# A decoder layer on eight cores: seams between stages, a group of sums on GpSimd, and a bias added by TensorE

## The chip, the cores and the metric

The kernel runs on all 8 cores of one Trainium2 chip, the same program on each. Every core takes one prompt sequence (2048 tokens) and 16 of the 128 sample sequences (8 tokens each), 2176 rows in all, and goes through the whole layer with them: the cores exchange nothing. The metric is the device time of the slowest core in microseconds (us), the median of several executions.

## The reference

One decoder layer of width 1024, cut to what matters:

```python
mod = silu(c) @ w_ada + b_ada            # six chunks of 1024: shift, scale, gate for both halves
h = rms_norm(x, g1) * (1 + scale_m) + shift_m
z = h @ w_in                             # [s5_u 512 | gm_u 512 | gm_v 512 | gate_a 1024 | gate_b 1024]
y5, h_re, h_im = s5_scan(s5_u, ...)      # 32 groups, 64 complex states each, h[t] = A h[t-1] + B u[t], y = Re(C h) + D u
za = gelu(y5) @ w_s5_glu + b_s5_glu
y_a = za[..., :1024] * sigmoid(za[..., 1024:])
yg, v_rows = gmlp_gate(gelu(gm_u), gelu(gm_v), ...)   # 128 x 128 causal mixing in chunks, 8 heads
y_b = yg @ w_gm_out
x = x + gate_m * ((sigmoid(g_a) * y_a + sigmoid(g_b) * y_b) @ w_out)
h2 = rms_norm(x, g2) * (1 + scale_f) + shift_f
up = h2 @ w_up                           # 5632 columns, then a causal convolution of width 3 along t
x = x + gate_f * ((gelu(gate) * val) @ w_down)
y = rms_norm(x, final_g)
```

Outputs beside y are the last scan states, the last two up-projected rows of each sequence (the convolution's new state) and the sample rows of v.

## The kernel before

There are five stages, each a block with its own program for every engine, and a barrier of all engines between two of them.

**Front** (`stage_front`, 0 to 167 us in the profile). It normalizes and transposes x into hT (channels on partitions), 512 tokens at a time: `turn(b)` on TensorE multiplies x tiles with diagonals of 1/rms that VectorE's `diag(t)` makes, and `evict(b)` on ScalarE (even k) and on VectorE (odd k) applies the modulation. `proj(b)` makes the scan's input uT. In the gaps the constants of the scan are built: `wp_group(sg)` on VectorE makes powers of A times B in WP, `la_kc(i)` on TensorE turns them into LA and multiplies them into KC, and `lc_group(jg)` on VectorE makes the output matrices LC (four groups, for positions 2jg and 2jg + 1 of a chunk of 8 tokens). A group is four multiplies of 128x512 and four sums of 64x512; `evict(b, quarter, group)` puts a quarter of one between two evictions. The rotation tables (sines and cosines of the scan's angles, in four quarters) are computed by `table_angle(qq)` on VectorE and `table(qq)` on ScalarE and written to a scratch in memory by SyncE. GpSimd issues the w_ada loads and adds b_ada to the first four modulation rows (`row(j)` on TensorE, 8 matmuls each).

**Scan** (`stage_s5`, 167 to 274 us). VectorE runs eight iterations n over two pairs of groups each: P and Q are products of the states' input, in PSUM, with the two tables; M is their rotation, a scan over 256 chunks gives G, the same products again give the states HS for the output. `la(n)` on TensorE makes that PSUM input; `y(q)` sums `y_inner` (KC) and `y_outer` (LC times HS) for a quarter of the channels; ScalarE applies the GELU. Between them TensorE makes modulation chunks 4 to 7 (`mod(j)`); GpSimd adds their bias, for 4 and 5 also adds 1 and multiplies by g2, and writes them out. SyncE loads the tables of iteration n into one of two buffers E.

**Mix** (`stage_mix`, to 568 us): the gMLP branch and the merge. The change doesn't touch it.

**Out** (`stage_out`, to 649 us): 17 tiles of output projection, residual and norm; each tile's rows are transposed two steps later into hT (L1657).

**ConvFFN** (`stage_ffn`). TensorE works through `units`. ("up", part, i, w) is a chunk of 128 up-projected columns (w = g or v: 1024 tokens, 16 matmuls of 512 columns; s: the sample rows), 22 chunks in part 0 and in part 1; ("down", t) is a tile of the down-projection, 8 after part 0 and 9 after part 1; ("tail", b) transposes 8 chunks of the last rows for the new convolution state. Unit u uses the PSUM quarter u % 4 and waits for the release of unit u - 4 by VectorE (`s_free`). GpSimd multiplies gelu(gate) with val (`mult`, `mult_s`) and issues the w_up and w_down loads. At the stage's start it also prepares the old convolution state in pastT (five operations, the past taps).

## Time and profile before

| what | value |
|---|---|
| median of the runs (3) | 1161.84 us (1161.52 to 1317.27) |
| the profiled execution | 1164.58 us, span of its slowest core 1163.0 us |
| spans of the 8 cores | 1146.6 to 1163.0 us |
| TensorE busy / VectorE / ScalarE / GpSimd | 90% / 66% / 43% / 26% of the span |
| bytes moved by DMA on a core | 120.23 MB, mean 103 GB/s |

The profile is of one execution, on its slowest core. Busy time is the time in which an engine executes, matmuls with modelled ends, so a busy TensorE need not be at its peak. The granted clock (PEclk) is the share of TensorE's full clock, 2.4 GHz, that the chip granted: 0.5 is 1.2 GHz. In a timeline a row has a start, a duration, an engine, a line of the kernel, an operation with its tiles and shapes, how many instructions are merged, and in brackets how long the engine was idle before it and what ended that. PE is TensorE, PEld its weight loads, DVE VectorE, ACT ScalarE, POOL GpSimd; SPq and POOLq are queues of DMA issues.

### The profile page before, as it was taken

To read this page: it belongs to the slowest core of one execution; us is meant where nothing else is said; L and a number is where in the kernel's file an instruction comes from. 1 tells how busy PE (TensorE), PEld (TensorE's weight loads), DVE (VectorE), ACT (ScalarE), POOL (GpSimd) and SP (SyncE) were. 2 spreads that over 40 slices of the span, in tenths; PEclk is the share of its full clock that TensorE was granted. 3 is DMA by queue.
4 is the path that set the end of the run, shared out by engine and by line. 5 is a ranking of instruction groups with operands and counts; after the bars stand their busy time and mean duration, and the time that the engine had idled before them with its cause. 6 is when DMAs were issued, how large, how long until landed. Compare 5 with 4: busy or idle time off the path is not lost. (4 is left out here: it accounts for less than half of the span.)

```text
span 1163.0 us, 18966 instructions; the slowest of 8 cores (1146.6 to 1163.0 us)
## 1 busy us (share of the span) xinstructions
PE 1048.0 (90%) x6544; PEld 558.9 (48%) x6544; DVE 764.0 (66%) x1228; ACT 498.0 (43%) x729; POOL 301.5 (26%) x271
## 2 busy tenths in 40 slices
PE   2499936888999989999999799999999999997996
PEld 2486623445655535444444344444444554554443
DVE  6767759994556635555599577777324999996322
ACT  2635532554344435544355444455113555551111
POOL 4011102214100111210000355554224445441322
PEclk9889965678999989999999799999999999998998
DMA  9876257937200244572399399995124455520232
GB/s 151 197 151 149 39 187 146 188 75 83 61 2 2 32 42 69 76 138 65 138 244 253 110 130 131 131 132 74 73 103 128 61 72 73 74 37 27 91 109 91
DMA packets 133803, 120.23 MB, mean 103 GB/s; under 512 B 35620, under 2 KB 117316, under 8 KB 133676
## 3 DMA queue, kind: packets, MB, share of 16 engines
q0 software_dynamic: 102576, 52.47, 35.6%
q1 hardware_dynamic: 31132, 66.53, 17.5%
q8 instruction: 54, 0.88, 0.3%
q14 instruction: 41, 0.34, 0.1%
HBM read 147.28 MB, written 23.61 MB: 147 GB/s over the span
## 5 line engine op out<-in xcount | busy, mean ns | idle before, releaser
L1892 PE MATMUL pp<-hT,gy_region 128*128 128x512 bf16 (+1 forms) x1408 | 310.4, 381 | 1.6 <-PEq L1611 1.6
L1892 PEld LDWEIGHTS pp<-hT,gy_region 128*128 128x128 bf16 x1408 | 136.6, 98 | 166.3 <-issue 5.6
L1904 PE MATMUL pp<-wdn,aT 128*128 128x512 bf16 x748 | 163.5, 382 | 2.3 <-DVEq L2078 2.3
L1795 POOL TENSOR_TENSOR aT<-Cg,Cv 128x1024 bf16<-128x1024 f32 (+1 forms) x44 | 103.4, 2350 | 121.8 <-DVE Cv L2002 65.8
L1904 PEld LDWEIGHTS pp<-wdn,aT 128*128 128x128 bf16 x748 | 73.5, 98 | 91.6 <-issue 4.8
L1956 ACT ACTIVATE junk<-x1t 128x1024 bf16<-128x1024 f32 x17 | 18.0, 1057 | 148.0 <-POOL x1t L1807 148.0
L1929 ACT ACTIVATE Cv<-pp,bcv,wc 128x1024 f32<-128x1024 f32 (+1 forms) x44 | 53.0, 1205 | 64.8 <-PE pp L1892 64.8
L1807 POOL TENSOR_TENSOR x1t<-x1t,yt 128x512 f32<-128x512 f32 x34 | 43.0, 1265 | 133.1 <-DVE yt L2045 133.0
L1929 ACT ACTIVATE Cg<-pp,bcv,wc 128x1024 f32<-128x1024 f32 (+1 forms) x44 | 53.0, 1205 | 52.6 <-PE pp L1892 52.6
L1549 DVE SCALAR_TENSOR_TENSOR tB<-tB,tZ 128x512 f32<-128x512 f32 (+1 forms) x40 | 24.4, 611 | 77.8 <-ACT tZ L1435 77.5
L1367 PE MATMUL pp<-hT,wga 128*128 128x512 bf16 (+1 forms) x320 | 67.0, 353 | 3.8 <-DMA wyb<-w_gm_out 3.8
L1382 PE MATMUL pp<-hT,wgb 128*128 128x512 bf16 (+1 forms) x320 | 65.4, 347 | 0.0
L2045 DVE TENSOR_TENSOR yt<-pp,gf_bc 128x512 f32<-128x512 f32 x34 | 23.4, 688 | 57.2 <-PE pp L1904 54.2
L1648 PE MATMUL pp<-wo_gated,mergedT 128*128 128x512 bf16 x256 | 57.5, 379 | 1.6 <-PEq L1250 1.6
L1186 POOL DMA_DIRECT2D gy_region<-w_up x22 | 20.5, 933 | 127.0 <-DVE xtB L1690 92.1
L908 PE MATMUL pp<-uT,LA 32*128 32x272 bf16 x256 | 26.9, 389 | 25.1 <-DVE fin_s L1089 13.3
L1945 ACT ACTIVATE Cg<-Cg 128x1024 f32<-128x1024 f32 (+1 forms) x44 | 46.2, 1051 | 7.0 <-DVE Cg L2008 6.2
L1367 PEld LDWEIGHTS pp<-hT,wga 128*128 128x128 bf16 x320 | 29.1, 99 | 35.0 <-issue 5.6
L1999 DVE SCALAR_TENSOR_TENSOR Cg<-pp,wc,Cg 128x1023 f32<-128x1023 f32 x22 | 28.2, 1283 | 26.3 <-ACT Cg L1929 26.3
L1431 ACT ACTIVATE tA<-pp 128x512 f32<-128x512 f32 (+1 forms) x40 | 21.4, 534 | 55.5 <-PE pp L1367 55.5
L1382 PEld LDWEIGHTS pp<-hT,wgb 128*128 128x128 bf16 x320 | 29.0, 98 | 30.2
L2050 DVE RECIPROCAL rs_all<-rs_all 128x1 f32<-128x1 f32 x17 | 2.8, 164 | 57.2 <-ACT rs_all L1958 57.2
(335 smaller groups left out, 1899.5 us busy)
## 6 DMA issues: line engine op xcount, KB each, us to landing
gy_region<-w_up POOLq DMA_DIRECT2D x44, 512.0 KB, 7.6
xt<-x SPq DMA_DIRECT2D x17, 512.0 KB, 11.1
x1t<-x_scratch SPq DMA_DIRECT2D x17, 512.0 KB, 3.4
y<-x1t SPq DMA_DIRECT2D x17, 512.0 KB, 2.6
wad<-w_ada POOLq DMA_DIRECT2D x8, 1024.0 KB, 14.5
wdn<-w_down POOLq DMA_DIRECT2D x8, 704.0 KB, 8.6
xtB<-x SPq DMA_DIRECT2D x9, 512.0 KB, 7.0
x_scratch<-xtB SPq DMA_DIRECT2D x9, 512.0 KB, 8.3
```

What stands on the lines that cost most here:

```text
L908: ins = e.matmul(pb[2 * ri + par][:, 0:NCH], LA[rows, q, s_, ri, :], uT[rows, q, s_, :], start=(s_ == 0), stop=(s_ == 7), tile_position=(3 ...
L1367: ins = e.matmul(pb[0][:, 0:tn], wga[r][:, k, :], hT[:, k, t0:t0 + tn], start=(k == 0), stop=(k == 7))
L1382: ins = e.matmul(pb[1][:, 0:tn], wgb[r][:, k, :], hT[:, k, t0:t0 + tn], start=(k == 0), stop=(k == 7))
L1549: e.scalar_tensor_tensor(bb[:, 0:tn], bb[:, 0:tn], 1.0, z[:, 0:tn], ALU.add, ALU.mult).then_inc(s_br, 1)
L1648: ins = e.matmul(pb[2 * (t % 2) + h], mergedT[:, k, t * 128:(t + 1) * 128], w[:, k, h * 512:(h + 1) * 512], start=(k == 0), stop=(k == 7))
L1795: e.tensor_tensor(aT[:, i, 0:m], Cg[n % 2][:, 0:m], Cv[n % 2][:, 0:m], ALU.mult).then_inc(s_at, 1)
L1807: e.tensor_tensor(x1t[m % 2][:, sl], x1t[m % 2][:, sl], yt[:, sl], ALU.add).then_inc(s_yr, 1)
L1892: ins = e.matmul(ps[:, c0:c0 + n_], W[:, k, half, :], h2T[:, k, t0 + c0:t0 + c0 + n_], start=(k == 0), stop=(k == 7))
L1904: ins = e.matmul(ps[:, h * 512:(h + 1) * 512], aT[:, kc, loc:loc + 128], wdn[:, kc, h * 512:(h + 1) * 512], start=(kc == 0), stop=(kc == 21))
L1929: e.activation(C[:, 0:m], pp[at[un] % 4][:, halo:halo + m], AF.Identity, bias=bcv[:, c:c + 1], scale=wc[:, c, 2:3]).then_inc(s_tap, 1)
L1945: e.activation(Cg[n % 2][:, 0:m], Cg[n % 2][:, 0:m], AF.Gelu_apprx_tanh).then_inc(s_ge, 1)
L1999: e.scalar_tensor_tensor(C[:, 1:NA], ps[:, 0:NA - 1], wc[:, c, 1:2], C[:, 1:NA], ALU.mult, ALU.add).then_inc(s_t1, 1)
```

## The change

Front and scan. The rotation table's first quarter stays in SBUF (K.E0, shared by both stages), is not written to the scratch and not loaded again. The matmuls of `la(0)` are issued at the end of the front. VectorE's order changes: `lc_group(0)` goes before `kc(1)`, `wp_group(2)` in quarters into `evict(0)`, and LC group 3 goes to GpSimd (`lc_last`, with scratch in hT) ahead of the bias load for row 0. The scan's P, Q, M and G change places from one iteration to the next, and the wait for the states of iteration n stands behind P and Q of n + 1. The bias of chunks 4 to 7 is loaded as one row and added by a ninth matmul with a row of ones (for chunks 4 and 5 with two rows, the second gives the 1), in fp32; GpSimd keeps only the multiply by g2.

Out and ConvFFN. The past taps go to the start of the output stage, still on GpSimd. The first two up units are issued in the output stage, in steps 17 and 18, each ahead of the transposes of that step. Four of six tail units go behind up chunks 11, 13, 17 and 19 of part 1, and the PSUM quarter of unit u is (u + 3) % 4.

```diff
@@ -101,7 +101,7 @@
-        E = [mk("E%d" % i, [128, 1024]) for i in range(2)]
+        E = [K.E0[:, i, :] for i in range(2)]
...
@@ -172,12 +173,12 @@
-                for qq in range(4):
+                for qq in range(1, 4):
                     for ti in range(2):
                         e.wait_ge(s_ts, 2 * qq + ti + 1)
                         e.dma_start(out=K.scr_tab[:, ti, qq * 4:(qq + 1) * 4, :], in_=EB[qq][ti][:].rearrange("p (a c) -> p a c", c=256)).then_inc(s_to[ti], 16)
-                e.wait_ge(s_to[0], 64)
-                e.wait_ge(s_to[1], 64)
+                e.wait_ge(s_to[0], 48)
+                e.wait_ge(s_to[1], 48)
 
             @block.gpsimd
...
@@ -194,6 +195,22 @@
+                def lc_last():
+                    lv = [hT[:, 2 * i:2 * i + 2, 1536:2048].bitcast(F32).rearrange("p s (a b) -> p s a b", a=16) for i in range(4)]
+                    e.wait_ge(s_lcz, 1)
+                    e.wait_ge(s_CT, 10)
+                    e.wait_ge(s_wc, 4)
+                    e.wait_ge(s_ap, 1)
+                    for i, (A_, C_) in enumerate(((APr, CTr), (APi, CTi), (APr, nCTi), (APi, CTr))):
+                        e.tensor_tensor(lv[i], p2(A_, 7), w2(C_[:]), ALU.mult).then_inc(s_lc, 1)
+                    for ri in range(2):
+                        for gi in range(2):
+                            sl = slice(gi * 64, (gi + 1) * 64)
+                            e.wait_ge(s_lc, 4)
+                            if ri or gi:
+                                e.wait_ge(s_lcd, 2 * ri + gi)
+                            e.tensor_tensor(K.LC[sl, 6:8, ri, :, gi * 16:(gi + 1) * 16], lv[2 * ri][sl], lv[2 * ri + 1][sl], ALU.subtract).then_inc(s_lcd, 1)
                 e.wait_ge(s_mps, 3)
...
@@ -204,7 +221,10 @@
+                    if j == 0:
+                        lc_last()
+                    e.wait_ge(s_lcd, 4)
...
@@ -353,6 +373,15 @@
+                e.wait_ge(s_ua, 17)
+                e.wait_ge(s_la, 8)
+                e.wait_ge(s_kc, 12)
+                for ri in range(2):
+                    for s_ in range(8):
+                        for i in range(2):
+                            rows = slice(32 * i, 32 * i + 32)
+                            e.matmul(pb[2 * ri + i][:, 0:NCH], K.LA[rows, 0, s_, ri, :], uT[rows, 0, s_, :],
+                                     start=(s_ == 0), stop=(s_ == 7), tile_position=(32 * i, 0))
...
@@ -704,8 +746,8 @@
+                lc_group(0)
                 kc(1)
-                wp_group(2)
                 modulation()
...
@@ -730,7 +772,7 @@
-                evict(0, lc_quarter, 0)
+                evict(0, wp_quarter, 2)
...
@@ -754,7 +796,6 @@
-                lc_group(3)
...
@@ -780,18 +821,19 @@
-        bada = [rows[64:81, i * 512:(i + 1) * 512] for i in range(2)]
+        bias = [rows[32:34, i * 512:(i + 1) * 512] for i in range(2)]
...
-        P, Q, M, G = (mk("%s_pair" % nm, [128, 2, 512]) for nm in "PQMG")
+        E = [K.E0[:, :, i * 512:(i + 1) * 512] for i in range(2)]
+        PQMG = [mk("pair%d" % i, [128, 2, 512]) for i in range(4)]
         wGM = K.wGM
...
@@ -816,12 +858,10 @@
                     e.dma_start(out=pst, in_=K.scv[:, b * 1408:(b + 1) * 1408]).then_inc(s_past, 16)
-                tables(0)
...
@@ -858,27 +898,21 @@
-                        e.wait_ge(s_mrow, i - 1)
-                    e.dma_start(out=bada[i % 2], in_=K.bada.rearrange("(o n) -> o n", o=1)[:, c0:c0 + 512].to_broadcast([17, 512])).then_inc(s_ba[i % 2], 16)
+                        e.wait_ge(s_mps, i - 1)
+                    e.dma_start(out=bias[i % 2][0:1, :], in_=K.bada.rearrange("(o n) -> o n", o=1)[:, c0:c0 + 512]).then_inc(s_ba[i % 2], 16)
 
                 def row(j):
                     i = j - 4
                     m = mrow[i % 2]
                     e.wait_ge(s_mev, i + 1)
-                    e.wait_ge(s_ba[i % 2], 16 * (i // 2 + 1))
                     if j in (4, 5):
                         e.wait_ge(s_g2, 16)
-                        e.tensor_tensor(m, m, bada[i % 2], ALU.add).then_inc(s_mst, 1)
-                        e.wait_ge(s_mst, 2 * i + 1)
-                        e.tensor_scalar(m, m, 1.0, 1.0, ALU.add, ALU.mult).then_inc(s_mst, 1)
-                        e.wait_ge(s_mst, 2 * i + 2)
                         e.tensor_tensor(m, m, g2r[:, i * 512:(i + 1) * 512], ALU.mult).then_inc(s_mrow, 1)
-                    else:
-                        e.tensor_tensor(m, m, bada[i % 2], ALU.add).then_inc(s_mrow, 1)
-                    e.wait_ge(s_mrow, i + 1)
+                        e.wait_ge(s_mrow, i + 1)
                     c0 = 2048 + j * 512
                     e.dma_start(out=K.modrow[:, c0:c0 + 512], in_=m).then_inc(s_mo[i % 2], 16)
-                e.wait_ge(s_tab[0], 16)
+                e.memset(rows[32:34, 0:1041], 1.0).then_inc(s_ones, 1)
+                e.wait_ge(s_ones, 1)
                 load(4)
                 load(5)
...
@@ -915,8 +948,10 @@
-                        ins = e.matmul(pb[6][64:81, :], K.cT[:, k, :], wad[:, k, :], start=(k == 0), stop=(k == 7), tile_position=(0, 64))
-                    ins.then_inc(s_mps, 1)
+                        e.matmul(pb[6][64:81, :], K.cT[:, k, :], wad[:, k, :], start=(k == 0), stop=False, tile_position=(0, 64))
+                    r = 2 if j in (4, 5) else 1
+                    e.wait_ge(s_ba[i % 2], 16 * (i // 2 + 1))
+                    e.matmul(pb[6][64:81, :], ones[0:r, :], bias[i % 2][0:r, :], start=False, stop=True, tile_position=(32, 64)).then_inc(s_mps, 1)
...
@@ -1077,10 +1111,11 @@
-                    e.wait_ge(s_tab[n % 2], 16 * (n // 2 + 1))
-                    e.wait_ge(s_sps, n + 1)
+                    P, Q, M, G = PQMG if n % 2 == 0 else PQMG[2:] + PQMG[:2]
+                    if n >= 2:
+                        e.wait_ge(s_tab[n % 2], 16 * (n // 2))
                     if n:
-                        e.wait_ge(s_v, n_v)
...
@@ -1088,6 +1123,9 @@
+                    if n:
+                        e.wait_ge(s_HS, 2 * n)
+                        e.wait_ge(s_fp, 2 * n)
                     m0 = done(e.tensor_tensor(M[:, 0, :], P[:, 0, :], Q[:, 1, :], ALU.add))
                     m1 = done(e.tensor_tensor(M[:, 1, :], P[:, 1, :], Q[:, 0, :], ALU.subtract))
...
@@ -1111,9 +1149,6 @@
-                    if n < 7:
-                        e.wait_ge(s_HS, 2 * n + 2)
-                        e.wait_ge(s_fp, 2 * n + 2)
...
@@ -1630,7 +1667,17 @@
-
+                tmp = yg[:, 0:704].rearrange("p (c n) -> p c n", n=16)
+                p0, p1 = K.pastT[:, :, 1:17, 0], K.pastT[:, :, 1:17, 1]
+                w0 = K.wc[:, :, 0:1].to_broadcast([128, 44, 16])
+                w1 = K.wc[:, :, 1:2].to_broadcast([128, 44, 16])
+                e.memset(K.pastT[:, :, 0, :], 0.0).then_inc(K.s_fpast, 1)
+                e.tensor_tensor(tmp, p0, w0, ALU.mult).then_inc(K.s_fpast, 1)
+                e.wait_ge(K.s_fpast, 2)
+                e.tensor_tensor(p0, p1, w1, ALU.mult).then_inc(K.s_fpast, 1)
+                e.wait_ge(K.s_fpast, 3)
+                e.tensor_tensor(p0, p0, tmp, ALU.add).then_inc(K.s_fpast, 1)
+                e.tensor_tensor(p1, p1, w0, ALU.mult).then_inc(K.s_fpast, 1)
                 for n in range(K.NW):
...
@@ -1649,6 +1696,17 @@
+                    if step > NT - 1:
+                        half = step - NT
+                        if half == 0:
+                            e.wait_ge(s_ev, 8)
+                            e.wait_ge(K.s_wu[0], 32)
+                        else:
+                            e.wait_ge(s_gx, 2)
+                        for c0 in (0, 512):
+                            for k in range(8):
+                                ins = e.matmul(pp[3 - 3 * half][:, c0:c0 + 512], K.wu[0][:, k, half, 0:128], hT[:, k, c0:c0 + 512], start=(k == 0), stop=(k == 7))
+                        ins.then_inc(K.s_fps, 1)
                     if t >= 0:
...
@@ -1689,6 +1747,7 @@
+                                e.wait_ge(K.s_fpast, 5)
...
@@ -1762,8 +1821,11 @@
-        UP_B = [("up", 1, i, w) for i in range(1, 22) for w in "gvs"]
-        units = (UP_A + UP_B0 + [("down", t) for t in range(8)] + UP_B + [("tail", b) for b in range(6)] +
+        TAIL_AFTER = {11: 0, 13: 3, 17: 1, 19: 4}
+        TAILS = [0, 3, 1, 4, 2, 5]
+        TAIL_NEEDS = {0: 7, 3: 9, 1: 15, 4: 17, 2: 21, 5: 21}
+        UP_B = [un for i in range(1, 22) for un in [("up", 1, i, w) for w in "gvs"] + ([("tail", TAIL_AFTER[i])] if i in TAIL_AFTER else [])]
+        units = (UP_A + UP_B0 + [("down", t) for t in range(8)] + UP_B + [("tail", b) for b in TAILS[4:]] +
...
@@ -1870,7 +1922,9 @@
-                    ps = pp[u % 4]
+                    if u < 2:
+                        continue
+                    ps = pp[(u + 3) % 4]
                     if u >= 4:
...
@@ -1906,8 +1960,7 @@
-                        if b == 0:
-                            e.wait_ge(s_free, at[("up", 1, 21, "s")] + 1)
+                        e.wait_ge(s_free, at[("up", 1, TAIL_NEEDS[b], "s")] + 1)
```

What is cut: semaphores' names, the waits that go with the moved parts, the splitting of `wp_group` into quarters, the index (u + 3) % 4 in the readers of PSUM, the order of the tail rows' stores, and `tail_rows(b)` on VectorE, which holds the two copies of a tail block as before.

## Rows read from the trace of the kernel before

**Rows 1.** The page: first line, two groups (busy us, mean ns), a load.
```profile
span 1163.0 us, 18966 instructions; the slowest of 8 cores (1146.6 to 1163.0 us)
...
L1795 POOL TENSOR_TENSOR aT<-Cg,Cv 128x1024 bf16<-128x1024 f32 (+1 forms) x44 | 103.4, 2350 | 121.8 <-DVE Cv L2002 65.8
...
L1807 POOL TENSOR_TENSOR x1t<-x1t,yt 128x512 f32<-128x512 f32 x34 | 43.0, 1265 | 133.1 <-DVE yt L2045 133.0
...
wad<-w_ada POOLq DMA_DIRECT2D x8, 1024.0 KB, 14.5
```

**Rows 2.** By stretch: length, busy PE, PEld, DVE, ACT, POOL, clock, DMA share, GB/s.
```profile
649.00:656.00 7.00, 6.79 (x19) 2.55 (x20) 0.06 (x1) 0.18 (x1) 6.17 (x5) 0.57 0.81 215
664.00:811.00 147.00, 147.00 (x684) 66.62 (x683) 109.51 (x86) 70.54 (x63) 80.13 (x52) 1.00 0.92 117
888.00:1053.00 165.00, 164.99 (x1009) 84.37 (x1006) 154.44 (x245) 94.79 (x127) 76.93 (x61) 1.00 0.48 68
```

**Rows 3.** Timeline of TensorE, front and scan.
```profile
69.80 1.09 PE L243 MATMUL pp<-ident,gy_region 128*128 128x128 f32 x8
...
94.23 2.62 PE L333 MATMUL pp<-wad,cT 128*17 128x512 bf16 x8 [2.16 <-DMA wad<-w_ada]
...
219.78 0.65 PE L960 MATMUL pp<-HS,LC 128*32 128x272 bf16 x8 [1.37 <-DVE HS L1111]
...
242.76 0.65 PE L960 MATMUL pp<-HS,LC 128*32 128x272 bf16 x8 [0.93 <-DVE HS L1111]
...
265.43 1.58 PE L960 MATMUL pp<-HS,LC 128*32 128x272 bf16 x48
```

**Rows 4.** Timeline of all engines, 150 to 175 us.
```profile
160.19 2.29 ACT L403 ACTIVATE xt<-xt,nhalf 128x1024 f32<-128x1024 f32 x2 [2.57 <-DVE xt L603]
...
166.98 3.81 PE L908 MATMUL pp<-uT,LA 32*128 32x272 bf16 x32 [11.81 <-PEq L46]
...
174.27 1.22 DVE L1084 TENSOR_TENSOR P_pair<-pp,E 128x1024 f32<-128x1024 f32 x1 [7.14 <-DMA E<-scr_tab]
```

**Rows 5.** Timeline of all engines, 44 to 60 us.
```profile
50.99 0.69 DVE L559 TENSOR_TENSOR KC<-pp,bm 128x512 bf16<-128x512 f32 x1 [5.71 <-PE pp L250]
...
51.86 0.95 PE L233 MATMUL pp<-cT,wad 128*128 128x17 bf16 x32 [0.18 <-DMA wad<-w_ada]
...
54.00 2.90 DVE L545 TENSOR_TENSOR gy_region<-wvt 64x512 f32<-64x512 f32 x4
...
54.23 0.55 POOL L207 DMA_DIRECT2D bada_row<-b_ada  x1
...
58.40 1.95 PE L290 MATMUL pp<-dg,xt 128*128 128x128 f32 x7 [5.59 <-DVE dg L635]
```

**Rows 6.** Timelines of VectorE and of GpSimd, front and scan.
```profile
70.10 1.39 DVE L585 TENSOR_TENSOR LC<-wvt 64x512 bf16<-64x512 f32 x2
...
216.32 1.76 POOL L871 TENSOR_TENSOR st_mod_rows<-st_mod_rows 17x512 f32<-17x512 f32 x1
...
217.13 1.49 DVE L1110 TENSOR_TENSOR HS<-P_pair,Q_pair 128x510 bf16<-128x510 f32 x1 [0.17 <-DVE Q_pair L1101]
...
230.04 0.69 DVE L1110 TENSOR_TENSOR HS<-P_pair,Q_pair 128x510 bf16<-128x510 f32 x1 [0.24 <-DVE Q_pair L1101]
```

**Rows 7.** Timeline of all engines, 637 to 650 us.
```profile
637.91 0.61 PE L1657 MATMUL pp<-identb,hrB 128*128 128x128 bf16 x8
...
643.64 1.01 PE L1657 MATMUL pp<-identb,hrB 128*128 128x128 bf16 x8 [5.12 <-DVE hrB L1712]
...
646.64 1.01 PE L1657 MATMUL pp<-identb,hrB 128*128 128x128 bf16 x8 [1.99 <-DVE hrB L1712]
```

**Rows 8.** Timeline of all engines, 1047 to 1068 us.
```profile
1057.61 6.20 PE L1912 MATMUL pp<-ident,tail 128*34 128x128 f32 x40 [4.62 <-DVE tail L2026]
...
1059.30 0.47 POOL L1799 TENSOR_TENSOR aT<-Sg,Sv 128x134 bf16<-128x134 f32 x1 [0.71 <-ACT Sg L1949]
...
1066.86 1.60 PE L1904 MATMUL pp<-wdn,aT 128*128 128x512 bf16 x6 [2.26 <-DVEq L2078]
```

## Prediction of the time

> **What bounds the kernel now.** I read the page first for its own span and for the price of the helper operations [rows 1]. Then I read the busy time by stage [rows 2]. In both stretches of the ConvFFN's up-projection TensorE is busy to the last tenth and VectorE is busy 154.44 of 165 us in the second one: the reader is to see that only TensorE's own work can be shortened there, and that VectorE has little room beside it. So the change must earn its time where TensorE stands still, at the seams between the stages. The third view is the timeline at the seam from the front stage to the scan [rows 4]: TensorE is idle 11.81 us, VectorE then another 7.14 us for a table. The fourth is TensorE's order of time through front and scan [rows 3], the fifth the middle of the front [rows 5], the sixth VectorE's own order of time beside GpSimd's [rows 6]. The last two are the seam into the ConvFFN [rows 7] and the end of its up-projection [rows 8].
>
> **Front to scan: 9.8 us.** ScalarE's last pair of table sines waited 2.57 us for VectorE [rows 4]. VectorE was late because LC group 3 stood ahead of the last table angle. Without it the last sines follow the pair before, 2.57 us earlier. From their end in the trace, 160.19 + 2.29 = 162.48, to the first instruction of the scan, 166.98, lie 4.5 us of table store and barrier. They stay, since tables 1 to 3 are still written out (the store of table 0 was long done). So the scan starts at about 164.4. There VectorE no longer waits for la(0), which runs in TensorE's idle 11.81 us and costs 3.81 us there, so nothing, nor for table 0, which stays in K.E0. Its first multiply moves from 174.27 to 164.5. The two table loads leave SyncE's queue, so g2, past and the gMLP constants behind them come earlier. GpSimd no longer waits for the first table: its first w_ada load is issued some 9 us earlier, after one memset. The load takes 14.5 us to land [rows 1], about what la(1) and la(2) need before mod(4), so I cost it at nothing; if it lands late, mod(4) and the first y sum move with it, by up to 2 us.
>
> **Middle of the front: -1.5 us.** VectorE waited 5.71 us before kc(1) [rows 5]. LC group 0 is eight operations like the WP group behind kc(1), which took from 50.99 + 0.69 = 51.7 to 54.00 + 2.90 = 56.9, 5.2 us: it fits the hole. The modulation then needs only mod(3), which ends at 51.86 + 0.95 = 52.8, and the first turn could start near 54.3, not at 58.40, so 4.1 us earlier. Two things take that back. First, WP group 2 now goes into the gaps of evict(0), and its last quarter comes after the last eviction. The LC quarter in that place ran at 70.10 for 1.39 us [rows 6], yet la_kc(2), which needs that quarter now, started at 69.80 without a wait [rows 3]. Of the 4.1 us at most 4.1 - (71.5 - 69.8) = 2.4 are left. Second, GpSimd does LC group 3 from 54.23 on [rows 5]: eight operations, four of 512 elements at 1.27 us like L1807, four that write bf16 at 1.2 us (half of L1795's 2.35 us for 1024) [rows 1], so 10 us, to about 65 to 67. Rows 6 show what this does: VectorE's HS operation, on two SBUF operands, took 1.49 us while GpSimd added, and 0.69 us when it did not. The four diagonals and the eight WP operations lie in that stretch, and up to six of them wait 0.8 us each, 4.8 us, partly in VectorE's own gaps. Between +2.4 us (all hidden) and -4 us (2.4 less 4.8, and 1.6 for a TensorE left idle at 1.2 GHz) I take -1.5, nearer the lower end, since the WP quarters sit directly before la_kc(2). Behind la_kc(2) the front is TensorE work in order, so the loss stays. The Trainium skill, SBUF — State Buffer, section "SBUF: two separate sides", calls the port pair of VectorE and GpSimd an exclusive lock that holds for a whole instruction, and Perfetto Trace Analysis, "Optimizing Scalar/DVE Operations", warns that moving work between the two might not help. The trace agrees (1.49 against 0.69 us). By that rule all of the 10 us would be taken from VectorE's operations on two SBUF operands, and this item would be at its lower end.
>
> **Scan: 0.** The bias goes from GpSimd to TensorE. Removed are two operations for each of chunks 4 and 5 and one for each of 6 and 7; a multiply by g2 stays. In rows 6 one such operation cost a VectorE operation 0.8 us; six are worth about 4 us. Moving the wait for HS behind the next P and Q saves a short wait in seven iterations, of the size of the 0.17 and 0.24 us that L1110 waits in rows 6, so some 2 us. But TensorE is next. From y(1) to y(2) it took 242.76 - 219.78 = 23.0 us, of which only the 0.93 us at the end were a wait for HS, and from y(2) to y(3) 22.7 us with no such wait at all [rows 3]. The 6 us of VectorE are therefore worth the waits for HS, 1.37 + 0.93 = 2.3 us. Against them stand four fp32 matmuls of 512 columns. Eight fp32 transposes of 128 columns took 1.09 us [rows 3], so one of 512 takes 0.55 us, or 1.1 at the half clock: 2.2 to 4.4 us for four. I take 0, with 5 us gained (TensorE's waits and a faster clock) and 3 us lost as the ends.
>
> **Scan to ConvFFN, over the output stage: 8.5 us.** Two up units, 32 matmuls of 512 columns, leave the ConvFFN's start. There they were dear: in the first 7 us 19 matmuls were done at a granted clock of 0.57 [rows 2], so 14 at 1.2 GHz (0.43 us) and 18 at 2.4 GHz (0.215 us, 684 in 147 us), 9.9 us. In the new place TensorE was idle 5.12 us before the second last transposes and 1.99 us before the last [rows 7]. The first unit, 3.45 us, ends at 642, before the transposes at 643.64: nothing. The second runs from 644.2 to 647.7, and the last transposes, which started at 646.64, wait 1.0 us for it, 0.4 of which their higher clock gives back. 9.9 - 0.6 = 9.3 us. If the short idle stretches drop TensorE to 1.2 GHz, the second unit takes 3.4 us more and the ConvFFN starts with 3 us lost again: 2.9 us. I take 8.5. The past taps, five GpSimd operations, move to the start of the output stage: hidden there under TensorE's first three tiles, and without that cover they would cost their 6 us. The w_up load for chunks 4 and 5 is issued after the first product and must land some 10 us later, within 1 us of need.
>
> **Tail rows: 1.5 us.** Down tile 8 started at 1066.86, the up-projection had ended at 1057.61 - 4.62 = 1053.0 [rows 8]. With two tail blocks left it waits for the sample product, done at 1059.30 + 0.47 = 1059.8, and for 12 transposes, so to 1060.3: 6.5 us. The four blocks moved forward cost TensorE 1.09 us each, 4.4 us, and VectorE two copies each; with VectorE as busy as it is [rows 2], up to 1.5 us a block, 6 us. That leaves 0.5 to 2.5 us.
>
> **The sum** is 9.8 - 1.5 + 0 + 8.5 + 1.5 = 18.3 us. The profiled execution's 1164.58 us (span 1163.0) would become 1146.3; its time lies 2.7 us above the median of the runs, 1161.84, which becomes 1143.5.
>
> **The rivals.**
> *All parts pay in full* (0.22): the scan's TensorE warms up and VectorE's 5 us come through, the front gives 2, the seam 9.3, the tail 2: 1161.84 - 9.8 - 2 - 5 - 9.3 - 2 = 1133.7. For it: the la matmuls of the scan's start took 3.81 us for 32 [rows 4], at the half clock. Against it: TensorE's 22.7 us a quarter without a wait [rows 3].
> *The seam runs cold* (0.13): the gain there is 2.9, sum 12.7, 1149. For it: the transposes in rows 7 took 1.01 us where warm ones took 0.61. The Trainium skill, TensorE: Matmul & The Clock Gate, "Part 4: PE-mode transpose", says transposes don't count as busy time for the clock. By that the seam between the two units would look idle, which would give this rival's time.
> *The change doesn't move the scan's start* (0.05): the table stores or the barrier hold it, as something other than the last sine was last. The 2.6 us are lost, and the w_ada load is late by 5 more: 18.3 - 7.6 = 10.7, 1151.
> *GpSimd's LC group is the new bound* (0.05), the case on the other side. In chunk 0 it now stands before the bias load, the add and the next w_ada load, and row(1) waited 2.16 us for that load already at 94.23 [rows 3]. At 1.25 us an operation it ends by 67 and the load of the bias lands before it is needed. It decides from about 1.7 us an operation on. At 5 us each (four-dimensional operands and the lock together) it ends 28 us later, and row(1) and all behind it come over 20 us late: 1143.5 + 22 = 1165, slower than before.
> The forecast has 0.55.
>
> **Chances.** From 1143.5 the forecast's own ends are 1139 and 1149. To leave out no more than 2 in 10, the range reaches from 1136, most of the full-pay case, to 1152, over the cold seam. A change within 2% (23 us) is about what a measurement of this kernel can't tell from none. Faster by more, below 1138.6, is most of the full-pay case and a corner of the forecast: 0.23. Slower by more, above 1185, needs GpSimd twice as slow as in its rival: 0.02. Within: 0.75.
>
> **What the profile of the changed kernel would show.** The scan's first P multiply near 164 to 167, right behind the stage's start, with no wait for a table. la(1) about 3 us behind it. In the scan, TensorE without a wait for HS between y(1) and y(3), and 9 matmuls a chunk. Before it, la_kc(2) at 70 to 73 behind a wait for WP, and VectorE operations of over 1 us beside the eight of GpSimd. At the seam, a granted clock near 1.0 over both units and at the ConvFFN's start, and its third unit 9 us earlier. Down tile 8 some 8 us after the last up unit. The prediction is wrong if the scan's quarters (y(1) to y(2), y(2) to y(3)) fall to 20 us (VectorE was the bound after all), if la_kc(2) is not late, if up units in the seam take 6.9 us, or if TensorE waits in the ConvFFN for w_up.

## The result: 12 us faster, six less than forecast

The changed kernel takes 1150.2 us (median of 20 runs) where the kernel before takes 1162.1 us beside it. The ratio is 0.9896, with a 95% interval of 0.988 to 0.9912: 12.1 us (10 to 14), about 1%, and so within the 2% that count as the same. The forecast was 1143.5 us in a range from 1136 to 1152. The range holds the time; the gain was put at 18.3 us and is 12.1.

In the profiled execution of the changed kernel two cores, 2 and 3, ran at a lower clock and took longer, so I read core 1, the core of rows 1 to 8, and means over cores 0, 1 and 4 to 7. The view of all cores:

```profile
core 1: 1142.6 us, clock 0.958
...
core 3: 1165.7 us, clock 0.927
```

**Front, middle.** The timeline of all engines of core 1, 46 to 76 us (start, length, engine, line, operation, in brackets the idle time before and what ended it), answers to rows 5:

```profile
54.88 4.41 DVE L674 TENSOR_SCALAR dg<-ident,rs_all 128x128 f32<-128x128 f32 x1
55.10 1.07 POOL L206 TENSOR_TENSOR hT<-APr,CTr 128x512 f32<-128x512 f32 x1
...
58.15 1.05 POOL L206 TENSOR_TENSOR hT<-APi,CTr 128x512 f32<-128x512 f32 x1
...
59.34 5.49 POOL L213 TENSOR_TENSOR LC<-hT 64x512 bf16<-64x512 f32 x4
...
59.44 0.77 PE L310 MATMUL pp<-dg,xt 128*128 128x128 f32 x2 [5.77 <-DVE dg L674]
59.47 1.22 DVE L674 TENSOR_SCALAR dg<-ident,rs_all 128x128 f32<-128x128 f32 x1
...
63.64 8.38 PE L310 MATMUL pp<-dg,xt 128*128 128x128 f32 x58 [0.64 <-DVE dg L674]
...
73.06 1.09 PE L263 MATMUL pp<-ident,gy_region 128*128 128x128 f32 x8
```

The first diagonal of turn(0) takes 4.41 us and ends with GpSimd's fourth product; the next three take 1.22, 1.23 and 1.22 us, beside its four subtractions. Without company such a diagonal takes 0.29 us. That is 4.12 + 3 x 0.93 = 6.9 us on the path: turn(0) starts at 59.44 instead of 58.40 [rows 5], its last matmuls at 63.64, and la_kc(2) at 73.06 instead of 69.80 [rows 3]. In the means turn(0) starts at 59.5 instead of 57.8, and la_kc(2) at 73.4 instead of 68.7.

**Front to scan, and scan.** TensorE's timeline of core 1 from 40 to 340 us, against rows 3 and 4:

```profile
99.73 3.57 PE L353 MATMUL pp<-wad,cT 128*17 128x512 bf16 x8 [4.39 <-DMA wad<-w_ada]
...
161.35 2.03 PE L383 MATMUL pp<-uT,LA 32*128 32x272 bf16 x32
173.46 3.81 PE L941 MATMUL pp<-uT,LA 32*128 32x272 bf16 x32 [10.08 <-DVE fin_s L1124]
...
209.84 1.03 PE L954 MATMUL pp<-st_mod_rows 2*17 2x512 f32 x2
...
215.17 0.43 PE L995 MATMUL pp<-HS,LC 128*32 128x272 bf16 x8
...
237.87 0.66 PE L995 MATMUL pp<-HS,LC 128*32 128x272 bf16 x8
...
260.49 1.58 PE L995 MATMUL pp<-HS,LC 128*32 128x272 bf16 x48
```

row(1) waits 4.39 us for its weights, where it waited 2.16 [rows 3]; in the means row(1) starts 23.9 us after la_kc(2) in both kernels. The ninth matmul of a chunk takes 1.03 us (L954, listed as two records). The quarters from y(1) to y(2) and to y(3) take 22.7 and 22.6 us, without a wait for HS. The timeline of all engines, 150 to 176 us, shows the seam:

```profile
159.51 2.35 DVE L642 SCALAR_TENSOR_TENSOR xt<-xt 128x1024 f32<-128x1024 f32 x2
...
161.67 4.26 ACT L432 ACTIVATE xt<-xt,nhalf 128x1024 f32<-128x1024 f32 x4
...
170.69 1.23 DVE L1119 TENSOR_TENSOR pair<-pp,E 128x1024 f32<-128x1024 f32 x1
```

The last angles no longer delay the sines. They end at 165.93, and 4.76 us later the first P starts, at once and without a table. That is 170.69 against 174.27 [rows 4]: 3.6 us won, where the sum had 9.8 - 1.5 = 8.3.

**Scan to ConvFFN.** TensorE's timeline, 616 to 650 us, against rows 7:

```profile
628.88 3.62 PE L1708 MATMUL pp<-hT,gy_region 128*128 128x512 bf16 x16
634.16 0.61 PE L1715 MATMUL pp<-identb,hrB 128*128 128x128 bf16 x8 [1.66 <-DVE hrB L1771]
634.60 3.62 PE L1708 MATMUL pp<-hT,gy_region 128*128 128x512 bf16 x16
638.05 0.61 PE L1715 MATMUL pp<-identb,hrB 128*128 128x128 bf16 x8
640.07 10.30 PE L1946 MATMUL pp<-hT,gy_region 128*128 128x512 bf16 x47 [1.41 <-PEq L1648]
```

Both up units run at 2.4 GHz, and so does the ConvFFN's start: 10.30 us for 47 matmuls are 0.22 us each. Between the two last groups of transposes lie 3.9 us instead of 3.0 [rows 7]. But core 1 doesn't show all of it. TensorE's timeline of core 5, 636 to 690 us:

```profile
667.55 22.82 PE L1946 MATMUL pp<-hT,gy_region 128*128 128x512 bf16 x105 [1.45 <-DMA gy_region<-w_up]
```

The first unit of chunk 4 waits 1.45 us for its w_up weights. Such a wait stands on four of the six cores (0.9, 1.4, 1.2 and 1.6 us on cores 4 to 7, mean over the six 0.9), and on none in the kernel before.

**Up-projection and its end.** The busy times of one stretch (columns as in rows 2), and then TensorE's timeline, 960 to 1062 us, against rows 8:

```profile
872.00:1038.00 166.00, 164.96 (x1012) 85.01 (x1011) 157.00 (x251) 93.17 (x126) 74.39 (x59) 1.00 0.47 68
```

```profile
973.44 7.07 PE L1946 MATMUL pp<-hT,gy_region 128*128 128x512 bf16 x32 [0.45 <-DVE Cg L2061]
...
1038.00 1.11 PE L1939 MATMUL pp<-hT,gy_region 128*128 128x136 bf16 x16
1044.17 2.72 PE L1965 MATMUL pp<-ident,tail 128*34 128x128 f32 x12 [5.06 <-DVE tail L2079]
1046.68 15.49 PE L1958 MATMUL pp<-wdn,aT 128*128 128x512 bf16 x63
```

TensorE doesn't keep its last tenth: it is idle 1.0 of 166 us, in three waits for VectorE (0.45 us before 973.44, later 0.22 and 0.37), where it was idle 0.01 of 165 before [rows 2]. All six cores show the three, each behind a tail block. VectorE is busy 157.00 of 166 us. Down tile 8 follows the last up unit after 7.6 us, not 13.9.

**By stage.** Measured between the same instructions, means in us; 8 cores before, the six undisturbed ones after:

| Stretch | before | after | won |
|---|---|---|---|
| start to the end of the projection | 155.0 | 159.3 | -4.3 |
| end of the projection to the first P | 17.3 | 9.5 | 7.8 |
| first P to the mix stage | 99.3 | 99.4 | -0.1 |
| mix stage | 289.7 | 289.8 | -0.1 |
| start of the output stage to the third up unit | 88.9 | 80.3 | 8.6 |
| third up unit to the last | 393.1 | 399.1 | -6.0 |
| last up unit to the end of the down-projection | 102.0 | 95.2 | 6.8 |

(88.9 and 393.1 are means of the six cores whose record of these matmuls is complete.) The lines that are far from the forecast are the first, -4.3 for -1.5, and the second, 7.8 for 9.8. The 6.0 us that the up units lost are made up of four tail blocks of 1.04 us, 1.0 us of waits for VectorE behind them, and 0.9 us of waits for w_up.

### The profile page after: what moved, and what is told of

It reads as the page before. It is cut to its first block and busy times, and to the rows that moved or that the text cites. A ratio compares the mean times of both kernels' runs of the same rounds, so it can differ in the third digit from the quotient of the medians.

```text
span 1165.7 us, 18980 instructions; the slowest of 8 cores (1135.6 to 1165.7 us)
## 1 busy us (share of the span) xinstructions
PE 1068.0 (92%) x6552; PEld 561.2 (48%) x6552; DVE 760.9 (65%) x1220; ACT 496.2 (43%) x729; POOL 303.5 (26%) x274
## 5 line engine op out<-in xcount | busy, mean ns | idle before, releaser
L1946 PE MATMUL pp<-hT,gy_region 128*128 128x512 bf16 (+1 forms) x1376 | 314.1, 390 | 2.6 <-PEq L1648 1.4
L1695 PE MATMUL pp<-wo_gated,mergedT 128*128 128x512 bf16 x256 | 68.5, 431 | 1.6 <-PEq L1287 1.6
L1695 PEld LDWEIGHTS pp<-wo_gated,mergedT 128*128 128x128 bf16 x256 | 26.9, 108 | 36.0 <-issue 33.1
L2052 DVE SCALAR_TENSOR_TENSOR Cv<-pp,wc,Cv 128x1023 f32<-128x1023 f32 x22 | 28.2, 1281 | 20.3 <-ACT Cv L1982 20.3
```

Source lines behind the costliest of these rows:

```text
L1695: ins = e.matmul(pb[2 * (t % 2) + h], mergedT[:, k, t * 128:(t + 1) * 128], w[:, k, h * 512:(h + 1) * 512], start=(k == 0), stop=(k == 7))
L1946: ins = e.matmul(ps[:, c0:c0 + n_], W[:, k, half, :], h2T[:, k, t0 + c0:t0 + c0 + n_], start=(k == 0), stop=(k == 7))
L2052: e.scalar_tensor_tensor(C[:, 1:NA], ps[:, 0:NA - 1], wc[:, c, 1:2], C[:, 1:NA], ALU.mult, ALU.add).then_inc(s_t1, 1)
```

## Experiments

Every ratio is to the kernel before on the same chip; the changed kernel has 0.9896.

**Who holds the diagonals.** Four kernels move GpSimd's LC group, or break it up. The first lets it start behind the diagonals:

```diff
                     e.wait_ge(s_ap, 1)
+                    e.wait_ge(s_dg, 4)
```

> The changed kernel with one wait more: GpSimd starts its eight LC operations only when VectorE has made the four diagonals of the first turn. Theory (GpSimd held the memory port that the diagonals need: in the changed kernel the first took 4.41 us, the others 1.22 us, against 0.29 us): the diagonals take 0.29 us again, the first turn starts near 55.2 us on core 1 instead of 59.44, la_kc(2) 2 to 4 us earlier than its 73.06, since some WP products may now meet the LC operations, and the time is 2 to 4 us under that of the changed kernel: ratio to the kernel before 0.986 to 0.988 instead of 0.9896. Rival (the front is late because LC group 0 and the wait for mod(3) moved the modulation, and the diagonals only filled the time): the first turn stays at 58.5 to 59.5, ratio 0.990.

Measured: 0.9856 (0.9832 to 0.988), 1145.2 us. The timelines of VectorE and of TensorE, core 1:

```profile
56.60 0.29 DVE L675 TENSOR_SCALAR dg<-ident,rs_all 128x128 f32<-128x128 f32 x1
...
62.00 1.54 DVE L574 TENSOR_TENSOR wvt<-APi,pastT 128x512 f32<-128x512 f32 x1
...
67.53 2.71 DVE L581 TENSOR_TENSOR gy_region<-wvt 64x512 f32<-64x512 f32 x2
```

```profile
73.26 2.02 PE L271 MATMUL pp<-CP,gy_region 128*128 128x128 f32 x16 [1.70 <-DVE KC L599]
```

The diagonals are back at 0.29 us. The mean start of turn(0) is 55.0 us, not 59.5, and the first P comes 6.4 us earlier in the mean. The WP products now meet the LC group (0.69 became 1.54, two subtractions 2.71 instead of 1.39), and kc waits 1.70 us. The rival falls: the modulation was not the cause.

The second moves the group to row(1):

```diff
-                    if j == 0:
+                    if j == 1:
                         lc_last()
```

> The changed kernel with GpSimd's LC group moved from before the bias load of row(0) to the same place of row(1), some 25 us later, where TensorE has a turn and a projection in order. Theory of the port: the diagonals take 0.29 us, the first turn starts near 55.2 us and la_kc(2) near 70 instead of 73.06; VectorE's two-operand products around 85 to 95 us get longer by up to 1 us each, but TensorE sets the time there; 3 to 5 us under the changed kernel, ratio 0.985 to 0.987, the best of this call. Rival (row(1)'s weights, landed 15.7 us after their issue, hold TensorE whatever comes before): TensorE waits longer for them by what the first turn gained, ratio 0.989 to 0.990.

Measured: 0.9909 (0.988 to 0.9937). Turn(0) starts at 55.6 us in the mean and la_kc(2) is early, as forecast, and yet nothing is left. The timelines of VectorE and TensorE, core 1:

```profile
78.16 5.07 DVE L618 TENSOR_TENSOR wvt<-APi,CTi 128x512 f32<-128x512 f32 x1
```

```profile
84.10 2.95 PE L311 MATMUL pp<-dg,xt 128*128 128x128 f32 x16 [3.80 <-DVE hT L685]
...
103.89 2.02 PE L271 MATMUL pp<-CP,gy_region 128*128 128x128 f32 x16 [3.70 <-DVE KC L599]
```

A product that takes 0.69 us took 5.07 us beside GpSimd's four; the eviction behind it was late, so TensorE stood 3.80 us in turn(1), and later 3.70 us for a KC block. From la_kc(2), counted from its first KC matmul, to row(2) it took 54 us in the mean instead of 47. My statement "TensorE sets the time there" was wrong: VectorE's evictions have no 4 us to spare. The rival (the wait for row(1)'s weights) isn't what shows either.

The third takes the group from GpSimd:

```diff
-                    if j == 0:
-                        lc_last()
...
                 table_angle(2)
+                lc_group(3)
                 table_angle(3)
```

> The changed kernel with LC group 3 back on VectorE, between the last two table angles, as in the kernel before. By my prediction the move was worth 2.6 us at the last sines less 1.5 us in the front, so this kernel would be about 1 us slower than the changed one (ratio 0.990 to 0.991). By the port theory the move costs about 4 to 6 us in the front and gives 2.6 us back at most, so this kernel is 1 to 3 us faster than the changed one (ratio 0.987 to 0.989), its first turn starts near 55.2 us, and the last sines wait for VectorE again by 2 to 3 us.

Measured: 0.9846 (0.9831 to 0.9861), 1144.5 us: 5.8 us faster than the changed kernel, and the intervals don't touch. That is more than the 1 to 3 us that I expected by the port theory. TensorE's timeline from 50 us, then ScalarE's and VectorE's from 145 us:

```profile
54.08 9.41 PE L307 MATMUL pp<-dg,xt 128*128 128x128 f32 x64 [1.98 <-DVE dg L669]
...
64.53 1.09 PE L260 MATMUL pp<-ident,gy_region 128*128 128x128 f32 x8
```

```profile
155.25 2.28 ACT L429 ACTIVATE xt<-xt,nhalf 128x1024 f32<-128x1024 f32 x2 [2.59 <-DVE xt L637]
```

```profile
162.13 1.23 DVE L1113 TENSOR_TENSOR pair<-pp,E 128x1024 f32<-128x1024 f32 x1
```

Both sides of the move stand here. The last sines wait 2.59 us for VectorE again, as in rows 4, and turn(0) and la_kc(2) start 5.4 and 8.5 us before those of the changed kernel (4.4 and 7.7 in the means). It also shows LC group 0 in the hole, and WP group 2 between the evictions, by themselves: turn(0) at 54.08 instead of 58.40, and la_kc(2) at 64.53 instead of 69.80, without a wait for WP. In the means they start 2.7 and 3.0 us before those of the kernel before.

The fourth chains the products, each waiting for the one before (the difference lies in about 0.15 us of pause):

```diff
+                        if i:
+                            e.wait_ge(s_lc, i)
                         e.tensor_tensor(lv[i], p2(A_, 7), w2(C_[:]), ALU.mult).then_inc(s_lc, 1)
```

> The changed kernel, with each of GpSimd's four LC products waiting for the one before. It tells apart what ends VectorE's wait. If VectorE gets its port as soon as one GpSimd instruction ends, wherever GpSimd stops for a wait, the first diagonal takes about 1 to 1.3 us instead of 4.41 and the next three 1.0 to 1.3 each, so that the first turn starts near 56 and not 59.4 us. If the port is held until GpSimd has done all the work that it has at hand, or if the diagonal waited for something else, it takes 4.4 us or more again.

One run, 1147.5 us, too few for a ratio. VectorE's and GpSimd's timelines, core 1:

```profile
54.69 1.39 DVE L676 TENSOR_SCALAR dg<-ident,rs_all 128x128 f32<-128x128 f32 x1
...
56.26 1.01 DVE L676 TENSOR_SCALAR dg<-ident,rs_all 128x128 f32<-128x128 f32 x1
```

```profile
54.92 1.07 POOL L208 TENSOR_TENSOR hT<-APr,CTr 128x512 f32<-128x512 f32 x1
56.13 1.06 POOL L208 TENSOR_TENSOR hT<-APi,CTi 128x512 f32<-128x512 f32 x1
```

The diagonals take 1.39, 1.01, 1.02 and 1.02 us, one between each two products, and TensorE's first matmul comes at 56.23. So VectorE is let in where GpSimd pauses, and not before: of four products in a row it waits for all four. (It stops for GpSimd even where its own record starts first: 54.69 against 54.92 here, 54.88 against 55.10 in the changed kernel.)

**The other parts, each undone alone.** Tail blocks behind the last up unit:

```diff
-        TAIL_AFTER = {11: 0, 13: 3, 17: 1, 19: 4}
-        TAILS = [0, 3, 1, 4, 2, 5]
+        TAIL_AFTER = {}
+        TAILS = [0, 1, 2, 3, 4, 5]
```

> The changed kernel with all six tail blocks behind the last up unit again. My term: forward they are worth 1.5 us (0.5 to 2.5). So down tile 8 starts 6 to 7 us later after the last up unit, the stretch from the third up unit to the last is 5 to 6 us shorter (393 instead of 399 us on undisturbed cores), and the time is 1 to 2 us over the changed kernel, ratio 0.990 to 0.992. Rival (the two copies of a block delay VectorE, which is as busy as TensorE in part 1, so the blocks cost more forward than at the end): the time falls by 1 us or more, ratio under 0.989.

Measured: 0.9914 (0.9893 to 0.9935). The down-projection ends 102.5 us behind the last up unit in the mean, not 95.2, and the up units take 394.9 us, not 399.1. The sign is as forecast in the traces, 7.3 us lost and 4.2 won; the difference of the ratios, 0.0018 or 2.1 us, is smaller than its uncertainty.

Up units 0 and 1 back in the ConvFFN:

```diff
-                    if step > NT - 1:
-                        half = step - NT
...
-                    if u < 2:
-                        continue
```

> The changed kernel without the first two up units in the output stage: they run at the start of the ConvFFN again; the past taps and the issue of the w_up loads stay where the change put them. My term: 8.5 us (9.3 warm, 2.9 cold). If it holds, the start of the third up unit comes 8.5 to 9.3 us later after the start of the output stage (89 us instead of 80.3) and the ratio is 0.9896 + 0.0075 = 0.997. By the rival of the cold seam the ratio would be 0.992.

Measured: 0.9982 (0.9944 to 1.0021), 10 us lost, and 89.3 us from the output stage to the third up unit on core 1. The cold seam falls: by it only 2.9 us would have been lost, and even the two intervals leave 5 us or more. No core waits for w_up any more. TensorE's timeline shows the idle time of rows 7 again:

```profile
632.98 1.01 PE L1704 MATMUL pp<-identb,hrB 128*128 128x128 bf16 x8 [5.12 <-DVE hrB L1760]
635.98 1.01 PE L1704 MATMUL pp<-identb,hrB 128*128 128x128 bf16 x8 [1.99 <-DVE hrB L1760]
```

The bias back on GpSimd:

```diff
-                    e.matmul(pb[6][64:81, :], ones[0:r, :], bias[i % 2][0:r, :], start=False, stop=True, tile_position=(32, 64)).then_inc(s_mps, 1)
...
+                        e.tensor_tensor(m, m, bada[i % 2], ALU.add).then_inc(s_mst, 1)
```

> The changed kernel with the bias of chunks 4 to 7 added by GpSimd again, as before, and eight matmuls a chunk; all else of the change stays, the later wait for HS too. The ninth matmul took 1.03 us a chunk in the trace of the changed kernel, 4.1 us for four. My term: 0 (from 5 us gained by the change to 3 lost). If TensorE sets the scan's time, this kernel is up to 4 us faster in the scan (from the first P to the mix stage 95 to 97 us instead of 98 to 99, ratio 0.986 to 0.989). If VectorE sets it, GpSimd's six operations cost VectorE some 0.8 us each again and this kernel is up to 4 us slower (ratio 0.990 to 0.993). My forecast lies between: 0.989 to 0.991.

Measured: 0.988 (0.9856 to 0.9905). From the first P to the mix stage it takes 98.2 us in the mean, the changed kernel 99.4 and, in its second profile, 98.9. The busy times of 170 to 270 us on core 1, first of the changed kernel in that second profile, then of this one:

```profile
170.00:270.00 100.00, 78.99 (x727) 41.19 (x728) 82.58 (x128) 43.59 (x47) 14.16 (x20) 0.74 0.63 121
```

```profile
170.00:270.00 100.00, 77.64 (x723) 41.70 (x724) 86.45 (x126) 44.65 (x48) 22.86 (x28) 0.72 0.63 122
```

The swap is there: TensorE gives up 1.4 us, VectorE is busy 3.9 us more. The edit takes back the ninth matmul alone: the later wait for HS stays, and neither it nor the past taps were undone by themselves. No gain by the ninth matmul shows; the ratio of this kernel can't be told from that of the changed kernel.

Table 0 written out and loaded again, la(0) in the scan:

```diff
-                for qq in range(1, 4):
+                for qq in range(4):
...
+                tables(0)
...
+                la(0)
                 la(1)
```

> The changed kernel with table 0 written out and loaded again at the scan's start, and la(0) computed there: the first P waits for both. The traces put 7.1 us on that wait on core 1 before, and 6 to 11 us over the cores from the end of the projection to the first P, of which 2.6 are the last sines. So the first P comes 5 to 9 us later after the end of the projection (9.4 us in the changed kernel, 15 to 18 here), and the ratio is 0.9896 + 0.005 to 0.008 = 0.995 to 0.998. If the table's wait were only covered by another one (the first w_ada load, the state rows), the later y sums would come at the same time and the ratio would stay under 0.992.

Measured: 0.9961 (0.9944 to 0.9978), 7.6 us lost. TensorE's matmuls and VectorE's P, core 1:

```profile
166.07 3.81 PE L935 MATMUL pp<-uT,LA 32*128 32x272 bf16 x32 [9.25 <-PEq L46]
...
170.58 1.23 DVE L1112 TENSOR_TENSOR pair<-pp,E 128x1024 f32<-128x1024 f32 x1 [4.36 <-DMA E<-scr_tab]
```

From the end of the projection to the first P it takes 13.6 to 16.9 us over the cores, where the changed kernel takes 9.3 to 9.8. The wait for the load is the part that differs from core to core. In the means that is 5.7 us more, and the scan behind it then takes 97.4 us instead of 99.4, so the traces alone show less than the ratio; I can't tell whether the scan hides a part of the loss.

**Versions that keep what gains.** First the changed kernel itself again, on the chip of the next three:

> The changed kernel itself on the chip of this call, to set the other three against. The ratio to the kernel before should be 0.9896 again, within its interval (0.988 to 0.991).

Measured: 0.9887 (0.9863 to 0.9912), as before.

The next has GpSimd's LC group behind the diagonals, and the bias load ahead of it:

```diff
+                    e.dma_start(out=rbad[:], in_=K.bada.rearrange("(o n) -> o n", o=1)[:, cs].to_broadcast([17, 512])).then_inc(s_rb, 16)
                     if j == 0:
                         lc_last()
-                    e.dma_start(out=rbad[:], in_=K.bada.rearrange("(o n) -> o n", o=1)[:, cs].to_broadcast([17, 512])).then_inc(s_rb, 16)
```

> The kernel with GpSimd's LC group behind the four diagonals (0.9856), and GpSimd issues the 34 KB bias load of row(0) before the LC group, not after it. There the bias load was issued at 69.64 us, and the second w_ada load waits for row(0)'s add, which needs it; from la_kc(2) to row(1) it took 24.2 us in the mean against 23.0. If that queue is what delayed row(1), this stretch falls to 23 us or less and the time by about 1 us, ratio 0.984 to 0.986. If the w_ada transfer itself sets row(1), nothing changes: 0.985 to 0.987.

Measured: 0.9852 (0.9823 to 0.9881). From la_kc(2), counted as above, to row(1) it takes 24.3 us, as without the edit (24.2): the queue on GpSimd isn't what holds row(1).

To that one the next adds the edit of the bias, shown above:

> The kernel before this one in the list, with the bias of chunks 4 to 7 on GpSimd too. Alone that was worth 0.0016 of the time, less than its interval. If it adds, the ratio is 0.982 to 0.984 and the scan (first P to the mix stage) takes 98.2 us in the mean, about 1 us less than with the ninth matmul.

Measured: 0.9844 (0.9819 to 0.987), and the scan takes 97.5 us in the mean.

And the last joins the edits of LC group 3 on VectorE and of the bias on GpSimd, both shown above:

> The changed kernel with LC group 3 on VectorE (0.9846 alone) and the bias on GpSimd (0.9880 alone against 0.9896). If both add: 0.983. It keeps table 0 in place, la(0), the two up units in the output stage and the tail blocks between the up units: the parts that gained.

Measured: 0.9852, with a wide interval (0.9812 to 0.9892). Between these three and the kernel with LC group 3 on VectorE nothing can be told apart. That one, 0.9846, is the simplest and has the narrowest interval: it beats both the kernel before (by 17.9 us) and the changed one (by 5.8 us).

## Why the time fell in the range, and the steps that failed

**Front to scan, 9.8 us: the mechanism holds.** On core 1 the time from the end of the projection to the first P fell from 19.1 to 9.3 us: 9.8. Over the cores the gain is 6 to 11 us, mean 7.8, because the wait for table 0 differed from core to core; so 9.8, read from one core, is 2 us too much for the mean. Store and barrier take 4.76 us, forecast 4.5. la(0) is done in idle time. la(1) comes 2.8 us behind the first P, forecast 3.

**Middle of the front, -1.5 us: this step failed, twice.** Its measure is the end of the projection, 4.3 us late in the mean, and with LC group 3 back on VectorE 3.8 us early. So GpSimd's LC group alone costs 8.1 us there, of which the last sines give back 2.4. My text said "up to six of them wait 0.8 us each, 4.8 us, partly in VectorE's own gaps". The list of the operations hit was right. The 0.8 us came from one HS addition, caught when half of a single GpSimd addition was over. Four GpSimd products without a pause are another case: the first diagonal waited 4.12 us more, the others 0.93 each, 6.9 us, and there is no gap to hide them, as TensorE waits for each of the four. And a diagonal's own row stood in the trace of before, where I did not look (timeline of all engines, 94 to 99 us):

```profile
96.51 0.28 DVE L635 TENSOR_SCALAR dg<-ident,rs_all 128x128 f32<-128x128 f32 x1
...
97.79 1.26 POOL L210 TENSOR_TENSOR mod_row<-mod_row,bada_row 17x512 f32<-17x512 f32 x1 [15.65 <-ACT mod_row L433]
97.79 1.34 DVE L635 TENSOR_SCALAR dg<-ident,rs_all 128x128 f32<-128x128 f32 x1
```

A diagonal started together with one GpSimd addition took 1.34 us, not 0.28: it waits for the whole of it. The Trainium skill, SBUF — State Buffer, "SBUF: two separate sides", names for VectorE's side of the lock operations with two SBUF inputs and those in a two-port mode, and VectorE: DVE Perf Modes, "Mode 2×_2P — use both read ports for one tensor", counts fp32 tensor_scalar from SBUF among the latter. The trace agrees: the diagonal is such an operation (0.29 us alone, 1.22 to 4.41 beside GpSimd), while the evictions, which read PSUM, stayed at 0.80 to 0.81 us throughout. On one point the measurement differs and decides. By the same section of the Trainium skill whoever starts first gets the lock for the whole instruction. Here the diagonal waited for four instructions, all of them recorded as starting after it. By the exclusive lock my text put the item at its lower end, -4; it came out at -4.3. I had the right rival in hand and took the milder value. That the two numbers lie so close is luck: GpSimd cost 8.1 us where the lower end had 6.4, and the new order of VectorE's work gave 3.8 where it had 2.4.

The second error went the other way. "Of the 4.1 us at most 4.1 - (71.5 - 69.8) = 2.4 are left" held the last WP quarter at its old time, though it follows turn(0) and its evictions and moves with them. Without GpSimd in the way la_kc(2) came 5.3 us earlier on core 1 (3.0 in the mean) and waited for nothing. la_kc(2) was found at 73.06, at the end of the span named (70 to 73), but not behind a wait for WP: the place was right and the cause was not.

**Scan, 0: right.** The quarters stayed at 22.7 and 22.6 us, no wait for HS, four times 1.03 us of new matmuls for 2.3 us of waits saved. VectorE was not the bound. Why the scan takes 97.6 us on one core and 102.9 on another stays open; so does a gain of about 1 us in the scan with the bias on GpSimd.

**Scan to ConvFFN, 8.5 us: right in its size, but for the load.** The traces show 8.6 less the 0.9 of the waits for w_up, so 7.7, and undoing it 10 (5 to 15 by the two intervals). The last transposes came 0.9 us late, forecast 1.0. Up units took 3.62 us, not 6.9. My text let the w_up load of chunk 4 land "within 1 us of need" at no cost, and named a wait for w_up as a sign of being wrong: that sign came, on four of six cores, with 0.9 to 1.6 us.

**Tail rows, 1.5 us: right as far as it can be told.** The four blocks cost the up-projection 5.1 us (6.0 less the 0.9 of waits for w_up; by the rows four times 1.04 and 1.0 of waits for VectorE), forecast 4.4 to 6, and gave 6.3 at down tile 8 on core 1, forecast 6.5. With 6.8 us at the end that leaves 1.7 in the traces; undoing them says 2.1, with an uncertainty larger than that.

**The sum.** The differences of the ratios, each times 1162 us: LC group -5.8, tails 2.1, up units 10.0, bias -1.9, table 0 and la(0) 7.6. Together 12.0 us, where 12.1 were measured; with uncertainties of 2 to 5 us each, so close an agreement is luck. It is the more so as LC group 0 and WP group 2 in their new places are undone in none of the five, and with LC group 3 on VectorE the front ends 3.8 us before that of the kernel before. Of the 6.2 us that the forecast had too much, the means by stage put 2.8 on the middle of the front, 2.0 on the seam into the scan and 0.9 on w_up. The forecast's own ends were 1139 and 1149, and 1150.2 us lies outside them. That it lies in the range is owed to the reach over the cold seam, a case that did not come.

**The rivals.** All parts in full: no, the front lost 4 us. The cold seam: no. The granted clock was 1.00 from 628 to 640 us, with 3.62 us a unit, although transposes stand between the two units, so what my text drew from the rule on transposes did not happen; the rival's time, 1149, came out for another reason. The scan's start not moved: it did move, by 3.6 us on core 1. GpSimd's LC group as new bound: the engine was the right one and the size, 20 us, was not. Its operations took 1.05 and 1.37 us, 9.7 in all, where I had put 10, but they cost by holding up VectorE's operations, not GpSimd's own queue; the kernel with the bias load first shows that the queue costs nothing.

## What to carry to other kernels

Work handed from VectorE to GpSimd is not off VectorE: look up every VectorE operation in the time of the move, ask which have all their operands in SBUF, and count GpSimd's whole unbroken run against the first of them, above all where TensorE waits for it. A piece of VectorE work of the same size in a gap of its own is often the cheaper place: here 2.4 us at the end instead of 8. Large sure gains are where TensorE stands still: filling two seams gave 7.6 and 10 us, as their idle times in the profile promised. And when one start moves, move everything that hangs on it before a later limit is called a limit; a load that must land within 1 us of its need is to be priced, not called free. Look for such waits on every core: core 1 had none.

## What the runs showed of the hardware

That the wait lasts as long as GpSimd's unbroken run was not expected: 4.41 us for a 0.29 us operation beside four products of 1.05 us, and 5.07 us for a 0.69 us product in the second experiment. A pause of 0.15 us between two GpSimd instructions, for a semaphore, let one VectorE operation in: 1.39, 1.01, 1.02, 1.02 us. The waiting goes both ways: in the first experiment, beside the WP products of VectorE, GpSimd's last product took 1.50 us instead of 1.05 and its subtractions 1.64 each (6.56 us for four) instead of 1.37.
